# VectorE forms all modulation columns of a three-block kernel from slots of their own, and the first eight feed-forward products run side by side

**Profiler page.** One profiled execution on the slowest core, in us unless ns is written; L12 is line 12 of the kernel. 1 busy time (PEld: TensorE's weight loads), 2 busy tenths in 40 slices (PEclk: granted clock), 3 DMA queues, 4 the chain that ended last, 5 costly groups with the idle time before them and its releaser, 6 DMA issues.

```text
span 4467.8 us, 39259 instructions
## 1 busy us (share of the span) xinstructions
PE 3845.9 (86%) x15348; PEld 2796.3 (63%) x15348; DVE 2034.4 (46%) x2592; ACT 1381.9 (31%) x1742; POOL 502.6 (11%) x248
## 2 busy tenths in 40 slices
PE   7887786879899898765799798998899888698998
PEld 7676565657688634433466446886677666486886
DVE  2434579963433313554233324333323766634433
ACT  2221222642322313433311113222433454423322
POOL 1000042333100001100011000000333122000000
PEclk9998988989999999877799899999999999799999
DMA  4434321212132211100011122222122111022322
GB/s 175 151 128 141 122 71 46 81 53 80 66 99 95 71 47 57 43 24 31 22 36 43 36 75 77 95 99 76 57 77 75 52 48 52 27 96 76 99 95 76
DMA packets 93674, 331.33 MB, mean 74 GB/s; under 512 B 10528, under 2 KB 11552, under 8 KB 93104
## 3 DMA queue, kind: packets, MB, share of 16 engines
q1 hardware_dynamic: 92048, 325.67, 22.2%
q10 hardware_dynamic: 1440, 3.15, 0.2%
HBM read 326.68 MB, written 2.10 MB: 74 GB/s over the span
## 4 chain that ended last, share of the span: by engine, by line
PE 69%; DVE 21%; ACT 7%; issue 2%; POOL 1%; DMA 0%; DVEq 0%; ACTq 0%; SPq 0%; POOLq 0%
PE bank L357 16%; PE bank L359 15%; PE bank L358 15%; PE bank L361 10%; DVE work L1796 7%; PE bank L399 2%; PE bank L755 2%; DVE scratch L1721 2%; PE bank L413 1%; PE bank L386 1%; DVE work L2349 1%; DVE work L1793 1%; DVE work L1738 1%; DVE scratch L1690 1%; PE bank L528 1%
## 5 line engine op out<-in xcount | busy, mean ns | idle before, releaser
L357 PE MATMUL bank<-work_split,weight_ring_high 128*128 128x512 f32 x3632 | 1482.7, 408 | 285.1 <-DVE weight_ring_low L1630 108.4
L358 PE MATMUL bank<-work_split,weight_ring_high 128*128 128x512 f32 x3632 | 1442.7, 397 | 0.0
L359 PE MATMUL bank<-work_split,weight_ring_low 128*128 128x512 f32 x3632 | 1440.5, 397 | 0.0
L357 PEld LDWEIGHTS bank<-work_split,weight_ring_high 128*128 128x128 f32 x3632 | 700.5, 193 | 493.6 <-issue 149.2
L358 PEld LDWEIGHTS bank<-work_split,weight_ring_high 128*128 128x128 f32 x3632 | 701.4, 193 | 153.4 <-issue 12.0
L359 PEld LDWEIGHTS bank<-work_split,weight_ring_low 128*128 128x128 f32 x3632 | 699.0, 192 | 150.8
L1016 ACT ACTIVATE weight_ring_high<-weight_ring 128x1024 fp32r<-128x1024 f32 (+1 forms) x460 | 482.6, 1049 | 574.7 <-PE bank L359 411.3
L1630 DVE TENSOR_TENSOR weight_ring_low<-weight_ring,weight_ring_high 128x1024 fp32r<-128x1024 f32 (+1 forms) x316 | 381.7, 1208 | 408.6 <-ACT weight_ring_high L1016 402.5
L361 PE MATMUL bank<-work,weight_ring 128*128 128x512 f32 x1152 | 536.5, 618 | 11.7 <-issue 5.7
L1630 POOL TENSOR_TENSOR weight_ring_low<-weight_ring,weight_ring_high 128x1024 fp32r<-128x1024 f32 x144 | 354.2, 2460 | 772.8 <-ACT weight_ring_high L1016 770.2
L361 PEld LDWEIGHTS bank<-work,weight_ring 128*128 128x128 f32 x1152 | 222.8, 200 | 275.7 <-issue 272.3
(11 more groups left out here) (318 smaller groups left out, 3168.6 us busy)
## 6 DMA issues: line engine op xcount, KB each, us to landing
weight_ring<-weights SPq DMA_DIRECT2D x576, 512.0 KB, 3.3
weight_ring<-weights SPq DMA_DIRECT2D x24, 384.0 KB, 3.0
weight_ring<-weights SPq DMA_DIRECT2D x24, 256.0 KB, 2.6
work<-x SPq DMA_DIRECT2D x1, 2048.0 KB, 8.2
work<-rel_rows ACTq DMA_DIRECT2D x8, 256.0 KB, 2.6
out<-work SPq DMA_DIRECT2D x1, 2048.0 KB, 6.3
constant_columns<-constants SPq DMA_DIRECT2D x1, 1408.0 KB, 11.1
weight_ring<-weights SPq DMA_DIRECT2D x8, 128.0 KB, 2.0
```

What stands on the lines that cost most here:

```text
L357: e.matmul(bank, pair(w[0], at), x, start=first, stop=False)
L358: e.matmul(bank, pair(w[0], at), x_low, start=False, stop=False)
L359: last = e.matmul(bank, pair(w[1], at), x, start=False, stop=end)
```

**Timings so far.**

| | before |
|---|---|
| time of the profiled execution | 4469.63 us |
| its span | 4467.8 us |
| mean granted TensorE clock | 0.923 of full speed |
| PE (TensorE) busy | 3845.9 us, 86% |
| DVE (VectorE) busy | 2034.4 us, 46% |
| ACT (ScalarE) busy | 1381.9 us, 31% |
| POOL (GpSimd) busy | 502.6 us, 11% |
| bytes moved | 331.33 MB, mean 74 GB/s |
| chain of waits | PE 69%, DVE 21%, ACT 7% |

**Reference program.**

```python
mod = jax.nn.silu(c) @ ada_w + ada_b          # c: (1, 1024), ada_w: (1024, 9 * 1024)
sh1, sc1, g1, sh2, sc2, g2, sh3, sc3, g3 = jnp.split(mod, 9, axis=-1)
u = modulate(x, sh1, sc1)                     # x * (1 + sc1) + sh1
y = swiglu(u, ffn1_w_gate, ffn1_w_up, ffn1_w_down)     # 1024 -> 2816 -> 1024
x = layer_norm(ALPHA * x + 0.5 * (1 + g1) * y, ln1_g, ln1_b)
...                                           # a mixer with sh2, sc2, g2
u = modulate(x, sh3, sc3)                     # the second feed-forward, same shapes as the first
y = swiglu(u, ffn2_w_gate, ffn2_w_up, ffn2_w_down)
...
```

**Change tried.** The modulation's 72 units leave the weight stream. They come from an input of their own (`ada_w_T`) into nine slots of the work area (tiles 54 to 71), and VectorE reduces all of them, the first 16 included. `x` is loaded in four pieces among the first units. For each of the eight input tiles VectorE forms its shift and scale column, modulates the tile, and the tile is split; TensorE then adds that tile's share to eight products at once (`gate` and `up` of four hidden tiles, in eight banks), with weight units laid out by input tile instead of by product. The low parts of these eight units are made by GpSimd. The small softplus of another stage and the scaling of `x` by GpSimd move behind. The same work is done in the rest of the kernel.

```diff
+ADA = 72
+ADA_RING = 9
+FIRST = ("ffn1",)
+    def ada_slot(self, i):
+        return self.t(54 + 2 * (i % ADA_RING), 2).rearrange("p a t -> p (a t)")
...
-    def pe_modulation(self, e, lo, hi):
-        PE = self.PE
-        bank = self.pe_take(e, "mat", "mod", lo)
-        for j in range(lo, hi):
-            u = self.pe_unit(("mod", j), [("ada_w", k, j) for k in range(KD)])
-            w = self.pe_weights(e, u)
-            e.wait_ge(*self.AC.at("c_ready"))
-            for k in range(KD):
-                last = e.matmul(bank[:, j - lo:j - lo + 1], pair(w, k), self.small[:, 336 + k:337 + k], start=k == 0,
-                                stop=k == KD - 1)
-            last.then_inc(PE.sem, PE.mark("mod", j))
+    def pe_modulation(self, n):
+        for _ in range(n):
+            self.ada_at.append(self.units)
+            yield
+        yield
+
+    def pe_first_products(self, e, st, products, src, ready):
+        PE = self.PE
+        keys = [(st, key, j) for j in range(UNIT // len(products)) for key, _, _ in products]
+        blocks = [(name, f0 + j) for j in range(UNIT // len(products)) for _, name, f0 in products]
+        banks = [self.pe_take(e, "lin" if i < 4 else "mat", *key) for i, key in enumerate(keys)]
+        for k in range(KD):
+            u = self.pe_unit((st, "first", k), [(name, k, f) for name, f in blocks])
+            high, low = self.pe_weights(e, u)
+            e.wait_ge(*ready(k))
+            x, x_low = src(k)
+            for i, key in enumerate(keys):
+                e.matmul(banks[i], pair(high, i), x, start=k == 0, stop=False)
+                e.matmul(banks[i], pair(high, i), x_low, start=False, stop=False)
+                e.matmul(banks[i], pair(low, i), x, start=False, stop=k == KD - 1).then_inc(
+                    PE.sem, PE.mark(*(key if k == KD - 1 else ())))
             self.unit_free[u] = PE.sem, PE.count
+            yield
...
     def pe_block1(self, e):
...
-        self.pe_modulation(e, 0, 8)
-        self.pe_modulation(e, 8, 16)
+        self.lane = "GP"
+        for _ in range(KD):
+            self.ada_at += [self.units] * 2
+            next(ffn)
+        self.lane = "VE"
         e.wait_ge(self.loaded["constants"], 16)
-        rest = itertools.chain(self.pe_modulation_later(16, 24), self.pe_modulation_later(24, 72))
-        pump(..., rest, 1.3)
+        rest = itertools.chain(self.pe_modulation(8), self.pe_modulation(48))
+        pump(ffn, rest, 1.33)
...
     def act_block1(self, e):
...
+        for k in range(KD):
+            self.act_split_tile(e, "ffn1", 8, 40, k, VE.at("ffn1", "in", k))
+            self.act_highs(e, "ffn1", "first", k)
...
+    def dve_ada_column(self, e, j):
+        VE = self.VE
+        i = self.ada_turn
+        self.ada_turn += 1
+        e.wait_ge(self.ada_loaded[i % ADA_RING], 16 * (i // ADA_RING + 1))
+        e.wait_ge(*self.AC.at("c_ready"))
+        VE.after(e).tensor_tensor_reduce(
+            out=self.S34, in0=self.ada_slot(i), in1=self.t(52, 2).rearrange("p a t -> p (a t)"), scale=1.0, scalar=0.0,
+            op0=ALU.mult, op1=ALU.add, accum_out=self.mod[:, j:j + 1]).then_inc(VE.sem, VE.mark("ada", i))
...
     def dve_block1(self, e):
...
+        for k in range(KD):
+            self.dve_modulation_first(e, k)
+            self.dve_modulated_tile(e, "ffn1", 0, k, (self.loaded[f"x{k // 2}"], 16))
+            self.split_low_tile(e, VE, "ffn1", 8, 40, k)
...
     def gpsimd_program(self, e):
...
+        for k in range(KD):
+            self.split_low_tile(e, GP, "ffn1", 8, 40, k)
+            self.lows(e, GP, "ffn1", "first", k)
+        self.pool_scaled(e, "ffn1", lambda k: t(16 + k), lambda k: (self.loaded[f"x{k // 2}"], 16))
...
     def sync_program(self, e):
...
+        order = [h * KD + k for k in range(KD) for h in range(2)] + list(range(2 * KD, ADA))
         for u, (blocks, _, column) in enumerate(self.plan):
+            while i < ADA and (self.ada_at[i] <= u or (i >= ADA_RING and self.ada_at[i - ADA_RING] + RING <= u)):
+                if i >= ADA_RING:
+                    e.wait_ge(*VE.at("ada", i - ADA_RING))
+                e.dma_start(self.ada_slot(i), d["ada_w_T"][order[i] * P:(order[i] + 1) * P, :]).then_inc(
+                    self.ada_loaded[i % ADA_RING], 16)
+                i += 1
...
+            if u < KD and u % 2 == 0:
+                e.dma_start(t(u, 2), x[:, u:u + 2, :]).then_inc(self.loaded[f"x{u // 2}"], 16)
```

More of the change, by code:

```diff
@@ L265, in __init__ @@
         self.loaded = {n: sem(f"loaded_{n}") for n in
-                       ("c_rows", "c_columns", "vectors", "x", "constants", "narrow", "gate_up", "spatial",
+                       ("c_rows", "vectors", "x0", "x1", "x2", "x3", "constants", "narrow", "gate_up", "spatial",
                         "spatial_bias", "bias0", "bias1")}
+        self.ada_loaded = [sem(f"ada_loaded{i}") for i in range(ADA_RING)]
         self.stored = sem("stored")
@@ L279, in begin @@
             self.plan, self.columns, self.split_units, self.split_at = [], 0, [], {}
+        self.ada_at = []
         self.turns, self.occupant = dict.fromkeys(RINGS, 0), [None] * 8
-        self.next_high, self.next_low = 0, {"VE": 0, "GP": 0}
+        self.next_high, self.next_low, self.ada_turn = 0, {"VE": 0, "GP": 0}, 0
     def t(self, i, n=None):
@@ L403, in pe_layer_norm @@
             self.pe_sum(e, (st, "var"), self.AC.at(st, "square", k), k, self.S[k % 2])
-    def pe_modulation(self, e, lo, hi):
-        PE = self.PE
-        bank = self.pe_take(e, "mat", "mod", lo)
-        for j in range(lo, hi):
-            u = self.pe_unit(("mod", j), [("ada_w", k, j) for k in range(KD)])
-            w = self.pe_weights(e, u)
-            e.wait_ge(*self.AC.at("c_ready"))
-            for k in range(KD):
-                last = e.matmul(bank[:, j - lo:j - lo + 1], pair(w, k), self.small[:, 336 + k:337 + k], start=k == 0,
-                                stop=k == KD - 1)
-            last.then_inc(PE.sem, PE.mark("mod", j))
-            self.unit_free[u] = PE.sem, PE.count
@@ L418, in pe_modulation_later @@
-    def pe_modulation_later(self, lo, hi):
-        for j in range(lo, hi):
-            self.pe_unit(("mod", j), [("ada_w_T", k, j) for k in range(KD)])
+    def pe_modulation(self, n):
+        for _ in range(n):
+            self.ada_at.append(self.units)
             yield
         yield
+    def pe_first_products(self, e, st, products, src, ready):
[13 more added lines that the diff above has]
+                    PE.sem, PE.mark(*(key if k == KD - 1 else ())))
+            self.unit_free[u] = PE.sem, PE.count
+            yield
@@ L425, in pe_feed_forward @@
     def pe_feed_forward(self, e, st, products, n_hidden, down, after):
         u, ready = (lambda k: (self.r(40 + k), self.r(8 + k))), (lambda k: self.low_ready(k, st, "u"))
+        ahead = 0
+        if st in FIRST:
+            yield from self.pe_first_products(e, st, products, u, ready)
+            ahead = UNIT // len(products)
         for first in range(0, n_hidden, 8):
@@ L430, in pe_feed_forward @@
             for j in ks:
-                for key, name, f0 in products:
+                for key, name, f0 in products if j >= ahead else ():
                     drain(self.pe_product(e, "lin", (st, key, j), name, f0 + j, u, ready))
@@ L453, in pe_block1 @@
         t = self.t
-        e.wait_ge(self.loaded["c_columns"], 16)
-        self.pe_modulation(e, 0, 8)
-        self.pe_modulation(e, 8, 16)
+        ffn = self.pe_feed_forward(e, "ffn1", [("gate", "ffn1_w_gate", 0), ("up", "ffn1_w_up", 0)], KF, "ffn1_w_down",
+                                   self.pe_residual_sums(e, "ffn1", "mean", lambda k: t(16 + k), False))
+        self.lane = "GP"
[3 more added lines that the diff above has]
+        self.lane = "VE"
         e.wait_ge(self.loaded["constants"], 16)
-        rest = itertools.chain(self.pe_modulation_later(16, 24), self.pe_modulation_later(24, 72))
-        pump(self.pe_feed_forward(e, "ffn1", [("gate", "ffn1_w_gate", 0), ("up", "ffn1_w_up", 0)], KF, "ffn1_w_down",
-                                  self.pe_residual_sums(e, "ffn1", "mean", lambda k: t(16 + k), False)), rest, 1.3)
+        rest = itertools.chain(self.pe_modulation(8), self.pe_modulation(48))
+        pump(ffn, rest, 1.33)
         drain(rest)
@@ L1069, in act_rms_std, with act_split_tile @@
         self.act_std(e, self.S[2], (st, name), 1e-6)
+    def act_split_tile(self, e, st, first, high, k, ready):
+        AC = self.AC
+        e.wait_ge(*ready)
+        AC.after(e).activation(self.r(high + k), self.t(first + k), ACT.Copy).then_inc(AC.sem, AC.mark(st, "u_high", k))
     def act_split_tiles(self, e, st, first, high, ready):
-        AC = self.AC
         for k in range(KD):
-            e.wait_ge(*ready(k))
-            AC.after(e).activation(self.r(high + k), self.t(first + k), ACT.Copy).then_inc(AC.sem, AC.mark(st, "u_high", k))
+            self.act_split_tile(e, st, first, high, k, ready(k))
```

(107 more changed lines are left out.)

**Forecast.** Modulation units in look-ahead and ring were taken to bound the first feed-forward, through late weight splits, a lower TensorE clock and a late start. Savings of 89 + 61 - 10 = 140 us gave 4335 us, range 4312 to 4378.

**After the run.** Change in run time: -3.2%.

The changed kernel takes 4331.92 us, median of four runs (4330.77 to 4333.81), against 4474.98 us before, median of four (4473.85 to 4476.0). The ratio is 0.9681 with a 95% interval of 0.9664 to 0.9698: faster by 143.1 us. The profiled execution took 4333.81 us with a span of 4332.0.

What follows compares the result with a forecast made beforehand.

Steps and rivals of the forecast that it cites:

- The later part of the first feed-forward: First feed-forward from 126 us: 1392 matmuls at 0.226 us take 315 us instead of 404, saving 89 us.
- VectorE's 56 columns: Later first feed-forward: columns of 1.3 us stay, 75 us spread over 315, and fit beside VectorE's other work.
- The start: Start of the first feed-forward: first matmul near 16 us, eight products end near 64 us instead of 125, saving 61 us.
- TensorE's 5.4 us for an input tile: Start, side-by-side products: each input tile costs TensorE 24 matmuls, 5.4 us.
- VectorE's work for an input tile: Start, side-by-side products: each input tile costs VectorE about 4.4 us.
- The drain of eight full banks: After the eight products: banks full at once must be drained before further weights are split, some 10 us of new waits.
- The way to the other side: Weight ring: SyncE waiting for 56 columns, 2.7 us each (151 us), plus drain gives about 4486 us; chance of slower 0.02.

**Why the prediction was right.**

The prediction gave 4335 us with a range of 4312 to 4378, and 4331.92 us was measured. **The main cause is the look-ahead of the weight splits.** In the kernel before, units with modulation columns counted among the two places that ScalarE and VectorE look ahead, so that a product's unit behind two of them was split only when its turn came. Thirteen waits of TensorE, 66.7 us, and a clock of 0.91 instead of 0.99 were the price. Mending that rule alone in the kernel before brought 83.2 us of the 143.1; the earlier start is the second cause.

- **The later part of the first feed-forward, forecast 89 us, measured 85.0, and 92.3 where no banks had to be drained.** The 85.0 are 62.3 us of idle time and 22.7 us of matmuls at a lower clock. The forecast came from the second feed-forward, the same code without modulation, where TensorE never stood still. Two runs show the reason. The kernel before with only the look-ahead rule mended, the columns still in the stream and the ring, took 4391.3 us, 83.2 us less. The changed kernel with places counted as of old took 4435.4 us, 103.4 us more: thirteen waits again for 63.5 us, a clock of 0.90, and one more wait of 13.6 us that the new order of the start adds. The slots that the columns now have of their own, that is ring space and transfers, gave a smaller part. This stretch took 413.1 us before, 333.4 with the rule mended, 320.8 with the slots too but the products one after the other, and 328.1 in the changed kernel. So the rule is worth 79.7 us and the slots 12.6, and the side-by-side order gives back 7.3.
- **The size of that term owes something to luck.** The prediction set 1392 matmuls at 0.226 us, 315 us, against the 404 us from 126 to 530. But the windows up to 530 record 1375 matmuls; the 1392 end near 537.7 us, so that 413.1 us stand against them, and 13 recorded matmuls of the residual sums (6.3 us) run among them and were left out. The two slips, 9 and 6 us, work against each other.
- **VectorE's 56 columns fit into the shorter stretch**, as argued (at 1.3 us they are 73 us, not the 75 that the prediction gives): VectorE is busy 188 of 328 us there.
- **The start, forecast 61 us, measured 52.6.** The first product was forecast near 16 us and came at 16.3. The side-by-side products were forecast to end near 64 us and ended at 72.1; the longest term of the forecast, TensorE's 5.4 us for an input tile, would by itself have given 59. The mis-sized term is VectorE's work for an input tile, put at 4.4 us with columns of 1.23 us, a duration measured while GpSimd stood still. From the start of the second tile to that of the eighth VectorE took 7.6 us a tile, its short waits for ScalarE included. With GpSimd at work beside it, a column took up to 3.4 us instead of 1.23 and a tile 2.5 instead of 0.55. VectorE's waits don't show transfers as the limit: it waited for them 6.6 us in all, the last time before 12.8 us. TensorE, idle for 5.9 us among these products while it waited for low parts of input tiles, also ran part of them slowly (clock 0.94, 49.9 us busy for what takes 43.5 at 0.226 us each). With the eight weight units' low parts moved from GpSimd to VectorE the products ended at 65 us, 7 us earlier, 2 of these because the first product started earlier.
- **The division of the start**: without the side-by-side order the kernel took 4353.1 us. VectorE's columns brought the end of the eighth product from 124.7 to 96.6 us; the new order, with its early splits, brought it on to 72.1.
- **The drain of eight full banks, forecast 10 us, measured 7.3**: one wait of 4.4 us and some 2.9 us of slower matmuls, found by comparing with the run whose products follow one another. The sum came out right in part because its misses cancel: 89 + 61 - 10 = 140 was forecast, and 92.3 + 52.6 - 7.3 = 137.6 measured in the traces, so the terms missed by 3, 8 and 3 us, and the sum by 2.
- **The way to the other side**, SyncE held up by its waits for VectorE's columns, did not come. The prediction feared that each of 56 columns could hold the ring up by 2.7 us. SyncE does wait for columns, 52 times and 115.3 us in all, but among TensorE's waits of the first 420 us none is for a transfer.

**What to carry to other kernels.**

When two stages run the same code and one of them is slower, divide the one by the other before anything else: here 0.226 us a matmul in the second feed-forward gave the size of the loss in the first within 4 us, though the two ends of the stretch must be those of the matmuls that are counted. A look-ahead that is counted in places of a mixed stream shrinks with whatever is mixed in; count it in units of the kind it serves, which here brought 83 us with one rule changed and no new memory. When durations are borrowed from a trace to price a new overlap of VectorE and GpSimd, ask whether the two ran at the same time where the durations were measured.

**What the runs showed of the hardware.**

- A VectorE instruction that begins while GpSimd works on the on-chip memory can be held until GpSimd's instruction has ended, and its recorded duration holds the wait: columns of 1.23 us were recorded with 2.1 to 3.4 us, a 128x512 tensor_scalar of 0.55 us with 2.5, a 128x2 addition of 0.17 us with 2.2. The recorded end lies 1.08 us behind GpSimd's for the columns, 0.29 for the tensor_scalar and 0.01 to 0.03 for the addition, each 0.14 to 0.26 us less than the duration alone. The Trainium skill's page "SBUF — State Buffer", section "Who interferes with whom", states this as a lock on a port pair shared by the two engines, held for a whole instruction, for VectorE instructions with two inputs in the memory or in a two-port mode. By that rule, the trace agrees: the columns and the addition have two such inputs, and in the first 60 us those that began while GpSimd worked ended only behind its instruction.
- The sixteen transfer engines moved 376 GB/s on average from 14 to 68 us, at a share of 0.97, in the variant with the low parts on VectorE, and 409 GB/s from 6 to 42 us in the changed kernel; the prediction had scaled 360 from the first 60 us of the kernel before.
- TensorE's clock stayed at 1.00 over 320.8 us without a wait, and over 333.4 us with twelve waits of at most 1.5 us, 8.8 in all. Behind the one wait of 4.4 us in the changed kernel the matmuls followed 0.43 us apart for some 5 us, in place of 0.23. Thirteen waits of about 5 us, spread over 413 us, went with a clock of 0.91: 22.7 us in slower matmuls on top of the 66.7 us of standing still.
